# Router work moved into the output projection, slot table by one-hot matmuls, expert results scattered by token, experts unrolled

**Profile.** One profiled execution on the slowest core, in us unless ns is written; L12 is line 12 of the kernel. 1 busy time (PEld: TensorE's weight loads), 2 busy tenths in 40 slices (PEclk: granted clock), 3 DMA queues, 4 the chain that ended last, 5 costly groups with the idle time before them and its releaser, 6 DMA issues.

```text
span 2041.6 us, 28522 instructions
## 1 busy us (share of the span) xinstructions
PE 1788.5 (88%) x11455; PEld 1513.4 (74%) x11455; DVE 585.2 (29%) x851; ACT 443.6 (22%) x780; POOL 234.2 (11%) x340
## 2 busy tenths in 40 slices
PE   6999999999999999989999989922988888888840
PEld 6999999998888888989999988811555555555520
DVE  4101103422323232552144372161111111111125
ACT  5222226413222222311221141100111111111111
POOL 0003300000000000000000000014111111111113
PEclk9999999999999999999999999955989998999975
DMA  5762221353444542666262533261999999999967
GB/s 163 196 167 86 86 86 65 107 165 109 145 151 133 161 156 92 209 216 229 72 233 88 185 98 124 109 258 53 377 405 406 405 403 410 409 407 403 407 234 245
DMA packets 168743, 431.37 MB, mean 211 GB/s; under 512 B 19605, under 2 KB 101397, under 8 KB 144074
## 3 DMA queue, kind: packets, MB, share of 16 engines
q1 hardware_dynamic: 134202, 335.35, 44.8%
q0 software_dynamic: 24208, 77.89, 11.3%
q10 hardware_dynamic: 10240, 16.79, 2.3%
HBM read 345.09 MB, written 92.74 MB: 214 GB/s over the span
## 4 chain that ended last, share of the span: by engine, by line
PE 69%; DMA 18%; DVE 5%; issue 3%; DVEq 1%; ACT 1%; POOL 1%; SPq 1%; ACTq 0%; POOLq 0%
PE ps L1851 14%; PE ps L1852 14%; PE ps L1853 14%; DMA E<-in_exp_w_dram 13%; PE ps L2035 7%; PE ps L2118 6%; PE ps L2140 3%; PE ps L2108 2%; DMA zT<-cbuf 1%; PE ps L1929 1%; PE ps L1939 1%; DMA FY<-yb,cix 1%; PE ps L1940 1%; PE ps L1954 1%; PE ps L1947 1%
## 5 line engine op out<-in xcount | busy, mean ns | idle before, releaser
L1851 PE MATMUL ps<-XH,WH 128*128 128x384 f32 (+1 forms) x1152 | 382.6, 332 | 0.0
L1853 PE MATMUL ps<-XH,WL 128*128 128x384 f32 (+1 forms) x1152 | 376.9, 327 | 0.0
L1852 PE MATMUL ps<-XL,WH 128*128 128x384 f32 (+1 forms) x1152 | 376.9, 327 | 0.0
L2118 PE MATMUL ps<-E,XT 128*64 128x256 f32 x1024 | 272.3, 427 | 68.3 <-issue 51.1
L2119 PE MATMUL ps<-E,XT 128*64 128x256 f32 x1024 | 273.5, 428 | 0.0
L2118 PEld LDWEIGHTS ps<-E,XT 128*64 128x64 f32 x1024 | 152.3, 154 | 139.7 <-issue 84.8
L1851 PEld LDWEIGHTS ps<-XH,WH 128*128 128x128 f32 x1152 | 216.1, 188 | 16.9 <-issue 16.6
L1852 PEld LDWEIGHTS ps<-XL,WH 128*128 128x128 f32 x1152 | 216.4, 188 | 0.0
L1853 PEld LDWEIGHTS ps<-XH,WL 128*128 128x128 f32 x1152 | 216.2, 188 | 0.0
L1851 PE MATMUL ps<-WH,XH 128*128 128x256 f32 (+1 forms) x720 | 204.2, 284 | 1.8 <-DVE WL L1385 1.8
L1852 PE MATMUL ps<-WL,XH 128*128 128x256 f32 (+1 forms) x720 | 204.1, 283 | 0.0
(11 more groups left out here) (314 smaller groups left out, 2260.0 us busy)
## 6 DMA issues: line engine op xcount, KB each, us to landing
E<-in_exp_w_dram SPq DMA_DIRECT2D x192, 1024.0 KB, 22.5
RAW<-in_w_in_dram SPq DMA_DIRECT2D x29, 1024.0 KB, 8.3
feat<-OF POOLq DMA_DIRECT2D x20, 1088.0 KB, 7.3
yb<-YS ACTq DMA_DIRECT2D x128, 128.0 KB, 7.2
SG<-feat SPq DMA_DIRECT2D x24, 544.0 KB, 4.4
tokd<-OT POOLq DMA_DIRECT2D x10, 1024.0 KB, 6.2
cbuf<-feat SPq DMA_DIRECT2D x16, 544.0 KB, 5.1
yb<-yt POOLq DMA_DIRECT2D x3, 2816.0 KB, 19.8
```

The costliest lines, as they stand in the source:

```text
L1851: pe.matmul(out, hi, mhi, start=start, stop=False)
L1852: pe.matmul(out, hi, mlo, start=False, stop=False)
L1853: return pe.matmul(out, lo, mhi, start=False, stop=stop)
L2118: pe.matmul(ps[0:BR, 2 + b, 0:DE], XT[b][:, k, :], E1[s][:, 1, k, :], start=(k == 0), stop=(k == KD - 1))
```

**Old kernel.**

| what | value |
|---|---|
| median of three runs | 2047.49 us |
| profiled execution, its own time | 2043.3 us |
| its span | 2041.6 us |
| instructions in the trace | 28522 |
| mean granted TensorE clock | 0.94 of full |
| busy: PE, PE weight load, VectorE, ScalarE, GpSimd | 1788.5, 1513.4, 585.2, 443.6, 234.2 us |
| DMA over the span | 431.37 MB, 211 GB/s |
| 1340 to 1360 us: PE, VectorE busy | 0.91, 16.48 us |
| 1380 to 1400 us: PE, VectorE, GpSimd busy | 0.00, 5.36, 14.79 us |
| 1450 to 1900 us: PE busy, DMA | 388.98 us, 405 GB/s |
| 1950 to 2042 us: PE busy, DMA | 14.28 us, 220 GB/s |

**Reference program.**

```python
x = x + mix @ w_out
xn2 = rmsnorm(x, n2)

lg = x2d @ rg_w + rg_b                       # 8 groups; x2d is xn2
grp = top1(lg); p_grp = softmax(lg)[grp]
le_g = (x2d @ re_w + re_b)[group grp]        # 8 experts of that group
top_v, top_i = lax.top_k(le_g, 2)
gate = p_grp * softmax(top_v)
eidx = grp * 8 + top_i
# slots of one expert are laid out in blocks, a block is computed with its expert's weights
hdn = silu(xblk @ w1[e]) * (xblk @ w3[e])    # w1, w3: 1024 x 256
yb = hdn @ w2[e]                             # w2: 256 x 1024
y = sum over the two experts of a token of gate * yb

out = rmsnorm(x + y, final_g)
```

**Modification.** Six things, all from the output projection on:

- The residual sums of all nine tiles stay on chip in one buffer, `X2`; `x2d` is gone.
- The best two experts of a tile, and its tokens' ranks, are found tile by tile within the output projection (`best_two`, `ranks`, `look_up`).
- The slot table is made on TensorE: for each of 18 columns of tokens a one-hot of the slot times the token's number (`A2`) and a one-hot of the block (`B`) are multiplied and summed in PSUM. The stationary has 128 columns, so that the table comes out twice, for gathering and for scattering. Gathers and scatters take their columns of indices straight from it.
- The output of an expert is scattered by token to `ytok` in one indirect DMA, and rows of empty slots are skipped. The zeros that were stored in `yb` at the start are gone.
- The 64 experts and the nine tiles of the combination are unrolled; gate weights are computed among the first experts; weights of experts are loaded from the last projection matmul on.
- In the combination, each tile's y is loaded with one plain DMA into a buffer of its own.

```diff
-    table = dram("slot_table", (BR * NBLK, 1), I32)
-    yb = dram("yb", (NBLK * BR, D))
+    ytok = dram("ytok", (2 * NTOK * 2, D // 2))
...
-        FY = [sb(f"FY{i}", [P, 2, D]) for i in range(2)]
+        FY = [sb(f"FY{i}", [P, 2, D]) for i in range(NT)]
...
-        def experts(eng, body, lo=0, hi=NE // RING, ends=True):
-            def turn(t, slots=range(RING)):
-                for s in slots:
-                    body(Expert(t, s))
-            if lo == 0:
-                turn(0)
-            with eng.Fori(max(lo, 1), hi - ends) as t:
-                turn(t)
-            if ends:
-                turn(hi - 1)
+        def experts(body):
+            for n in range(NE):
+                body(Expert(n // RING, n % RING))
...
 # sync
-            barrier(sp, 1)
+            sp.wait_ge(o_mm, NT)
...
+            def load_c(n):
+                rows = rows_of(n)
+                sp.dma_start(FY[n][0:rows], ytok.rearrange("(k n h) c -> n k (h c)", k=2, h=2)[n * P:n * P + rows]).then_inc(cy_in[n][0], 16)
...
 # gpsimd
-                pool.dma_start(x2d[tok(st.n, rows), :], X2[st.s][0:rows]).then_inc(n2_st[st.s], 16)
...
-            for t in range(NT):
-                for k in range(2):
-                    pool.indirect_dma_start(out=table[:, :], out_offset=bass.IndirectOffsetOnAxis(ap=dsti[:, k, t:t + 1], axis=0),
-                                            in_=slot[:, t:t + 1], in_offset=None,
-                                            bounds_check=BR * NBLK - 1, oob_is_err=False).then_inc(r_sc, 16)
-            pool.wait_ge(r_sc, 16 * 2 * NT)
...
+            def scatter_by(column, b):
+                pool.indirect_dma_start(out=ytok[:, :], out_offset=bass.IndirectOffsetOnAxis(ap=column, axis=0),
+                                        in_=YS[b][:], in_offset=None,
+                                        bounds_check=4 * NTOK - 1, oob_is_err=False).then_inc(y_st[b], 16)
+
+            def gather(st):
+                n, b = st.n, st.b
+                if n == 0:
+                    pool.wait_ge(r_ix, 1)
+                if n >= 2:
+                    pool.wait_ge(xg_tp, n - 1)
+                    pool.wait_ge(xg_in[b], st.u * 16)
+                gather_by(tidx[:, n:n + 1], b)
+
+            def scatter(st):
+                n, b = st.n, st.b
+                if n == 0:
+                    pool.wait_ge(r_ix, 2)
+                pool.wait_ge(y_ready, n + 1)
+                scatter_by(yidx[:, n:n + 1], b)
+
+            def expert(st):
+                gather(st)
+                if st.n >= 2:
+                    scatter(st.ahead(-2))
...
 # scalar
                 if st.after(2):
-                    act.wait_ge(y_st[b], st.u * 32)
+                    act.wait_ge(y_st[b], st.u * 16)
                 act.activation(YS[b][:], ps[:, 5 + b, :], ACT.Copy).then_inc(y_ready, 1)
-                act.wait_ge(y_ready, n + 1)
-                for i in range(2):
-                    act.dma_start(yb[bass.ds(n * BR, BR), i * 512:(i + 1) * 512], YS[b][i * BR:(i + 1) * BR, :]).then_inc(y_st[b], 16)
...
 # vector
+            def first_best(out, vals, best, scratch, n):
+                dve.scalar_tensor_tensor(out=scratch, in0=vals, scalar=best, in1=iom[:, 0:n], op0=ALU.is_equal, op1=ALU.mult)
+                dve.drain()
+                dve.tensor_reduce(out, scratch, AX.X, ALU.min)
+                dve.drain()
+            def best_two(n):
...
+                for k in range(2):
+                    dve.tensor_reduce(v12[:, k, n:n + 1], le[:], AX.X, ALU.max)
+                    dve.drain()
+                    first_best(ek[:, k, n:n + 1], le[:], v12[:, k, n:n + 1], tm[:], NE)
+                    dve.tensor_scalar(oh[:, k, n, :], iom[:, 0:NE], ek[:, k, n:n + 1], None, ALU.is_equal)
+                    dve.drain()
...
+                dve.tensor_tensor(m[0:rows], oh[0:rows, 0, n, :], oh[0:rows, 1, n, :], ALU.add)
+                dve.drain().then_inc(r_msk, 1)
...
+            def look_up(n):
+                dve.wait_ge(r_mm, n + 1)
+                for k in range(2):
+                    dve.tensor_tensor((tm, le)[k][:], oh[:, k, n, :], ps[:, 3, 0:NE], ALU.mult)
+                dve.drain()
+                for k in range(2):
+                    last = dve.tensor_reduce(rk[:, k, n:n + 1], (tm, le)[k][:], AX.X, ALU.add)
+                last.then_inc(r_rk, 1)
+                dve.drain()
             for n in range(NT):
                 resid(n)
                 if n:
                     logit_bias(n - 1)
+                    best_two(n - 1)
+                if n >= 2:
+                    look_up(n - 2)
             logit_bias(NT - 1)
-            barrier(dve, 1)
...
+            for i in range(2 * NT):
+                dve.tensor_scalar(A2[:, i, :], slf[:].rearrange("p a r -> p (a r)"), lof[:, i:i + 1], vaf[:, i:i + 1], ALU.is_equal, ALU.mult)
+                dve.tensor_scalar(B[:, i, :], iom, blf[:, i:i + 1], None, ALU.is_equal)
+                if i % 6 == 5:
+                    dve.drain().then_inc(r_ab, 1)
...
 # tensor
+            def ranks(n):
...
+                pe.matmul(ps[:, 3, 0:NE], ltri, msk[n % 2], start=True, stop=False)
+                pe.matmul(ps[:, 3, 0:NE], onesm, cum[n % 2][:], start=False, stop=True).then_inc(r_mm, 1)
             for n in range(NT):
                 if n + 1 < NT:
                     out_mm(n + 1)
                 if n:
                     logits(n - 1)
                 router(n)
+                if n >= 2:
+                    ranks(n - 2)
             logits(NT - 1)
-            barrier(pe, 1)
...
+            for i in range(2 * NT):
+                if i % 6 == 0:
+                    pe.wait_ge(r_ab, i // 6 + 1)
+                last = pe.matmul(ps[:, 2, 0:NBLK], A2[:, i, :], B[:, i, :], start=(i == 0), stop=(i == 2 * NT - 1))
+            last.then_inc(r_tb, 1)
```

More of the change, by code:

```diff
@@ L46 @@
 NOWHERE = 1 << 20
-EMPTY = 4 * NTOK
 BR_BITS = BR.bit_length() - 1
@@ L194, in trunk @@
         sb = sbuf(ph)
+        one64 = sb("one64", [P, NE])
+        slf = sb("slf", [P, 2, BR])
+        val = sb("val", [P, 2, NT])
+        pidx = sb("pidx", [P, 1])
+        hv = sb("hv", [P, 1])
+        gmn = sb("gmn", [P, 1])
+        ss4 = sb("ss4", [P, 1])
+        rt4 = sb("rt4", [P, 1])
+        rs4 = sb("rs4", [P, 1])
+        ph.close()
+        ph = ExitStack()
+        sb = sbuf(ph)
         sb("front_consts_1", [P, FRONT_CONSTS])
@@ L224, in trunk @@
         sb = sbuf(ph1)
-        X4 = [sb(f"X4{i}", [P, D]) for i in range(2)]
-        X2 = [sb(f"X2{i}", [P, D]) for i in range(2)]
+        X2 = sb("X2", [P, NT, D])
+        g2b = sb("g2b", [P, D])
         N2 = [sb(f"N2{i}", [P, D]) for i in range(2)]
         NTt = sb("NTt", [P, KD, P])
[L229 to L233, removed]
+        oh = sb("oh", [P, 2, NT, NE])
+        cum = [sb(f"cum{i}", [P, NE]) for i in range(2)]
+        le = sb("le", [P, NE])
+        tm = sb("tm", [P, NE])
+        g8 = sb("g8", [P, GROUPS])
+        iob = sb("iob", [P, NBLK], I32)
+        iov = sb("iov", [P, 2, NT], I32)
+        iop = sb("iop", [P, 1], I32)
+        gmx = sb("gmx", [P, NT, 1])
+        v12 = sb("v12", [P, 2, NT])
+        ek = sb("ek", [P, 2, NT])
+        rk = sb("rk", [P, 2, NT])
+        ph1.close()
+        ph1 = ExitStack()
+        sb = sbuf(ph1)
+        sb("x2_below", [P, NT * D])
+        gfb = sb("gfb", [P, D])
+        jf = sb("jf", [P, D])
+        sb("n2_below", [P, D])
+        gva = sb("gva", [P, NT, GROUPS])
+        gex = sb("gex", [P, NT, GROUPS])
+        gsm = sb("gsm", [P, NT, 1])
+        gd = sb("gd", [P, NT, 1])
+        gr = sb("gr", [P, NT, 1])
+        ove = sb("ove", [P, NE])
+        ovt = sb("ovt", [NOVF, NE])
+        ovc = sb("ovc", [NOVF, 1])
         ph1.close()
@@ L245, in trunk @@
         sb = sbuf(ph)
[L246 to L282, removed]
+        sb("front_consts_3", [P, FRONT_CONSTS])
+        E1 = [sb(f"E1{i}", [P, 2, KD, DE]) for i in range(RING)]
+        E2 = [sb(f"E2{i}", [P, 2, D]) for i in range(RING)]
         XT = [sb(f"XT{i}", [P, KD, BR]) for i in range(2)]
@@ L311, in trunk @@
         sb = sbuf(ph)
-        FY = [sb(f"FY{i}", [P, 2, D]) for i in range(2)]
-        FS = [sb(f"FS{i}", [P, D]) for i in range(2)]
-        FO = [sb(f"FO{i}", [P, D]) for i in range(2)]
[L315 to L320, removed]
+        sb("front_consts_4", [P, FRONT_CONSTS])
+        sb("ring_below", [P, RING * (2 * KD * DE + 2 * D)])
+        tE = sb("tE", [P, 2 * NT, NE])
+        rki = sb("rki", [P, 2, NT], I32)
+        hi = sb("hi", [P, 2, NT])
+        lo = sb("lo", [P, 2, NT])
+        pos = sb("pos", [P, 2, NT])
+        blk = sb("blk", [P, 2, NT])
+        cnt = sb("cnt", [P, NE])
+        cnti = sb("cnti", [P, NE], I32)
+        ovf = sb("ovf", [P, NE])
+        stw = sb("stw", [P, NE])
+        zr = sb("zr", [P, NBLK])
+        tv = sb("tv", [P, NBLK])
+        ph.close()
+        ph = ExitStack()
+        sb = sbuf(ph)
+        sb("front_consts_5", [P, FRONT_CONSTS])
```

(257 more changed lines are left out.)

307 lines of the change are left out of this document (105 added, 202 removed).

**Predicted.** The prediction took the expert stretch to be bound by DMA at 405 GB/s. Savings of 40 - 4 + 18 + 18 = 72 us off 2047.5 gave about 1975 us, range 1945 to 2005.

**Effect.** Slower: a run takes 17.0% more time than it did.

The changed kernel takes 2394.16 us (median of 4 runs, 2392.67 to 2394.47); the kernel before took 2046.65 us beside it. The ratio is 1.170, with a 95% interval of 1.168 to 1.172: 17% slower, where 1975 us were forecast.

A forecast was written before the change was run, and what follows sets the result against it.

The forecast's parts named there:

- this danger: Expert loop: gather for n+2, issued behind scatter of n-1, also waits for it; 10.3 us per expert, about 2100 us; slower 0.03.
- router stretch and longer output projection: After and within the output projection: 86 us shrink to about 46, 40 saved; added matmuls and VectorE steps cost some 4.
- expert stretch: The 553 us of experts, DMA-bound: scattering only filled slots halves y's store bytes, 0.3 us per expert, 18 us saved.
- tail: Last expert product to end, 76 us: with nine buffers VectorE sets the pace, 37 plus 20 us, 18 saved.
- its router terms: Work left behind the projection: 15 us VectorE steps, 7 slots, 6 one-hots, 2 matmuls and indices, 5 gather, 10 waiting; about 46.
- 20.4 halved: Expert loop if the gather waits for the scatter: 14.4 plus about 6 us over two experts, given as 10.3 each.
- 76 less 57: Tail: 76 us before, 57 expected from nine tiles (37) plus last scatter, first load, last norm and store (20); 18 saved.
- 16 steps at 0.3 us: Router: VectorE steps per tile; with two tiles and the last residual left behind the projection, 15 us.
- the 0.3 us: Expert stretch: DMA time saved per expert by scattering only filled slots, 2176 of 4096; 18 us in all.

**Why the prediction was wrong.**

**The main cause.** GpSimd executes in order, and the change put the scatter of an expert's y between two gathers. The gather of expert n+2 stands behind the scatter of expert n-1, and TensorE transposes the tokens of n+2 before it makes the output product of n, which the next scatter needs. So copy of y, scatter, gather, transposes and output product follow one another once per expert, 14.8 us against 8.6 before. With each scatter issued one expert later in GpSimd's order and nothing else changed the kernel took 2011.6 us instead of 2394.2; with only the wait for y put ahead of the gathers of the old kernel, which has no scatter, it took 2379.6 instead of 2045.5. Taking the wait out of one kernel and putting it into the other show the same cause.

The Trainium skill, page "PSUM — Partial Sum Buffer", section "Engine vs sequencer instructions", says that the queues of ScalarE, VectorE and GpSimd are strictly first in, first out. The trace agrees: GpSimd issues the gather 0.30 us after it has issued the scatter, on average, though the transposes that free the gather's buffer were done in the turn before.

**The step that failed.** The prediction saw this danger and priced it: if a gather waited for the scatter ahead of it as well, "the loop over two experts is 14.4 plus about 6 us, 10.3 per expert". If the landing stayed near 7 us, it held, the loop would give under 7 us per expert, less than DMA's 8.6. The landing did stay near that (7.8 us). What was wrong is how many experts one loop serves: it was divided by two, and it spans one. Two would be right if the output product that follows the transposes of n+2 were that of n+1; TensorE's order is hidden product of n+1, transposes of n+2, output product of n. Divided by one, the prediction's own terms, 7.2 plus about 6, already give 13.2 us per expert, and the links of the trace, with the median landing, 1.4 + 1.3 + 7.8 + 1.05 + 1.9 to 3.7 = 13.5 to 15.3 (measured 14.8). With these links the DMA pace of 8.6 is missed at any landing above about 3 us. So the kernel became slower without the condition that the prediction set for it, a gather that lands twice as late. The chance of 0.96 for a faster kernel rested on that count.

**Two things that lengthened the loop.** The first is the clock. From 1450 to 1900 us TensorE was busy for 260 of 450 us and its mean granted clock was 0.72, against 389 us and 0.93 before, and the eight matmuls of an output product took 3.68 us against 1.94. In these windows of the kernel after (columns: stretch, length, busy us of PE, PEld, DVE, ACT and POOL, granted clock, DMA share, GB/s) the clock is at half during the output product, near full during the hidden product that follows, and falls back to half within the wait for the gather:

```profile
1604.00:1609.00 5.00, 4.93 (x18) 2.00 (x18) 0.69 (x1) 0.15 (x1) 0.00 (x0) 0.50 0.00 0
1609.00:1612.00 3.00, 3.00 (x28) 1.96 (x29) 0.29 (x1) 0.45 (x1) 1.45 (x2) 0.97 0.63 216
1612.00:1616.00 4.00, 0.83 (x8) 0.29 (x4) 0.42 (x1) 0.38 (x1) 0.52 (x1) 1.00 0.99 385
1616.00:1620.00 4.00, 0.00 (x0) 0.00 (x0) 0.00 (x0) 0.00 (x0) 0.00 (x0) 0.50 0.96 328
```

With added products that kept TensorE busy in part of the wait the kernel took 2353.3 us, so at least 41 us of the 347 are the clock's. The second is the weights, which are asked for at the end of the output product, like the copy of y; with them asked for after the transposes the gather landed in 5.2 us and the kernel took 2244.7 us. The Trainium skill, page "DMA: Bandwidth & Descriptors", section "Issuing engines are not separate DMA queues", says that DMAs of the scalar, sync and gpsimd engines end up on the same 16 DMA engines; the trace agrees, with 7.8 us to land beside 3 MB of SyncE's weights and 2.95 us for the first gather of the kernel before, which had the engines to itself.

**What the rest of the change is worth.** The kernel with each scatter one expert later, 2011.6 us, shows the other terms of the sum (its profiled span was 2010.3 us, that of the kernel before 2041.6):

| term | forecast | measured |
|---|---|---|
| router stretch and longer output projection | 40 - 4 = 36 saved | 33.0 saved (to 1379.7) |
| expert stretch | 18 saved | 8.2 lost (561.2 against 553.0) |
| tail | 18 saved | 6.5 saved (69.4) |
| sum | 72 saved | 31.3 saved |

So without the loop, too, the kernel would have lain above the forecast range of 1945 to 2005 us. Small slips in the prediction's additions (its router terms add up to 45, not 46; 20.4 halved is 10.2, not 10.3; 76 less 57 is 19, not 18) changed nothing.

- Router: a tile's VectorE steps took 6.6 us (1338.85 to 1345.5 in the kernel after), where 16 steps at 0.3 us were forecast, 4.8; for all but the last tiles they hid behind the projection (TensorE was busy for 221.1 of the 226 us up to 1326, before the change for 220.0). The end of the projection differed by 2 us between two kernels that are alike up to there (1326.5 and 1328.6), so the forecast 4 us for its lengthening can't be told from that. One-hots, the 18 small matmuls at half clock and the index steps took 13.4 us (1360.84 to the first gather at 1374.27) where 6 and 2 were forecast; that accounts for the 5 us by which the stretch, 50.9 us, was longer than the 46 forecast.
- Experts: the y traffic fell as forecast. Gathers and stores of y took 5.1 and 8.2, together 13.3% of 450 us for 52 experts before, 1.15 us each, and gathers and scatters 9.6% for 50 in the kernel with the later scatter, 0.86 each: the 0.3 us. But the packets of the weights took longer, 88.5% for 161.5 MB before (2.47 us per MB) and 91.7% for 160.6 MB (2.57), 0.33 us an expert. The gain was given back within DMA. Why the same weight loads became 4% slower isn't shown. The rows of the kernel before, 1450 to 1900 us (packets, MB, share):

```profile
q1 hardware_dynamic: 22187, 161.53, 88.5%
...
q0 software_dynamic: 4126, 7.35, 5.1%
```

- Tail: the forecast left out two waits. After the last scatter GpSimd's drain at the barrier lasted 10.5 us with DMA idle, and no load of y began before it ended; and the first store of the combination, issued by SyncE after the nine loads and while they were under way, took 14.1 us to land and held the third output tile back, which has the first one's buffer. Rows of the kernel after: its drains (two, the shortest 46 and the longest 10523 ns), and the two pieces of the chain of waits.

```profile
L339 POOLq DRAIN  x2: 46/5284/10523, 2328.0 to 2338.6; - x2
```

```profile
2338.55 5.31 DMA FY<-ytok
...
2351.20 14.10 DMA out_dram<-FO
```

**What to carry to other kernels.**

When a store is moved onto the queue of an engine that also issues loads, write down for each engine the order of its instructions by index, follow the chain from the store back to itself through all engines, and count how many iterations it spans; the chain's time is divided by that number and by nothing else. One place in GpSimd's order decided here between 1.7% faster and 17% slower. Give the store one more step of lag than its data need, as long as its buffers allow it. And where an "issue" share appears ahead of one group of instructions, look at what that group reads and at the DMA that lands just ahead of it: here the idle time before the transposes was put down to "issue" in the changed kernel and for the most part to the gather in the old kernel with the wait added.

**What the runs showed of the hardware that was not expected.**

- A drain of GpSimd right after the last indirect scatter lasted 10.5 us, from 2328.0 to 2338.6, with no bytes moved by any DMA. What it waited for isn't shown.
- An indirect gather of one block (some 0.14 MB) needed 2.95 us alone, 5.2 where the weights were asked for some 6 us ahead of it, and 7.8 where they were asked for together with it, three transfers of 1 MB that took 7.8 us to land themselves.
- Added work made a kernel faster: 55 times 12 pairs of products into an unread bank, 41 us less. In the turn shown TensorE resumed work at 1599.75, after an idle time of 1.4 us, and the clock fell to half at about 1601.1, while it worked; without the added products it fell within the wait, at about 1616 in the turn shown.
- Asking for weights later made the kernel 149 us faster, because what mattered was not the weights but the small gather beside them.
